# First pass of an encoder layer as a written step list, x loads ahead of weight pieces, and a new cross attention order

### Which function is being tuned?

```python
n1 = rmsnorm(x, g_mix);  proj = n1 @ w_in            # q 512, k 128, v 128, u 512, gates 2048
q, k = rope(rmsnorm(q)), rope(rmsnorm(k))
a = softmax(q k^T / 8) v @ w_attn_up                 # 8 query heads, 2 kv heads, 2048 tokens
p = (pool(u) @ pool_w * pool_scale) @ w_pool_up      # windows 2, 4, 8, 16
h = x + (sig(g_a) * a + sig(g_p) * p) @ w_out
n2 = rmsnorm(h);  xq = n2 @ w_xq;  xk, xv = rmsnorm(mem) @ w_xkv     # 4 heads of 256, 256 memory tokens
h = h + softmax(xq xk^T / 16) xv @ w_xo
h = h + relu(rmsnorm(h) @ w_ff1)**2 @ w_ff2
out = rmsnorm(h)
```

### Which lines change?

`startup` becomes a string of steps, run in order. Four loads of x and two of the rotary tables are issued at the start of SyncE's queue; a weight piece is requested where its step (`wk`, `wq`, `wu`, `wm`, `wf`) stands, that is in GpSimd's queue behind the squares of x ahead of it. Steps: `x` squares a half, `s` sums it, `r` scales it to n1 and loads the half four later, `k v c` are the k and v matmuls and k's rotary part, `q d` those of q, `u` a tile of u, `a` a step of attention, `R` a rotary table, `M` the memory tokens, `wc` the constants, `wb` the query weights for later blocks. Attention steps in `startup` go from seven to eight. In CROSS, the last steps change places. (`Q` is a query projection, `S` scores and exponentials, `N` normalisation, `T` the transposes and a copy, `Phd` probabilities times values and a copy, `Ojn` the output projection of chunk j up to its n-th input.)

```diff
@@ -492,23 +492,22 @@
         def kv_rest(tb, b, bank):
             rope_rest(b, bank(), C_GK, C_GKS, kT[:, tb * 512:tb * 512 + 512], ("kT", tb))
 
+        STARTUP = ("x0 s0 x1 wk r0 wq s1 x2 wu r1 s2 x3 k0 v0 c0 r2 s3 x4 q0 r3 d0 q1 s4 u1 d1 x5 "
+                   "k1 a1 v1 c1 wm R3 a1 q2 r4 u1 s5 d2 a1 x6 r5 q3 u2 wf u1 s6 d3 v2 R2 x7 k2 a1 "
+                   "c2 r6 u2 u1 a1 s7 u1 r7 a1 M0 u2 wc k3 v3 c3 u1 u1 a1 u2 wm wb a1 u1")
+
         def startup(at):
 
             F = [Fm[:, k, :] for k in range(3)]
             cs2 = U[:, 12:16, :].bitcast(F32)
             RA = dict(t=F, tk=[("F", k) for k in range(3)], sq=U[:, 8, :], sqk=("U", 8), cs=cs[:], csk=["cs"], q="cs")
             RB = dict(RA, cs=cs2.rearrange("p (a b) n -> p a (b n)", a=2), csk=[("U", k) for k in range(12, 16)], q="cs2")
-            load_half(0, 0, XB0)
-            load_bg(P_KV)
-            load_half(0, 1, XB0)
-            load_piece()
-            load_rope(0, RA)
-            load_half(0, 2, XB0)
-            load_half(0, 3, XB0)
-            load_piece()
+            for i in range(4):
+                load_half(0, i, XB0)
+                if i == 1:
+                    load_rope(0, RA)
             load_rope(1, RB)
-            w_q, wk_q = piece(P_Q)
-            w_u, wk_u = piece(P_U)
+            w_q, w_u = [], []
             nu = [0]
             hold = {}
 
@@ -516,7 +515,7 @@
                 for _ in range(n):
                     kt = nu[0]
                     nu[0] += 1
-                    u_tile(kt, w_u, wk_u, mbank(), "act" if kt % 4 else "dve")
+                    u_tile(kt, *w_u, mbank(), "act" if kt % 4 else "dve")
 
             def k_mm(tb):
                 hold["b"] = mbank()
@@ -527,80 +526,54 @@
 
             def q_mm(ch):
                 hold["b"] = mbank()
-                rope_mm(ch * 1024, wk_q, w_q, 0, hold["b"], RA)
+                rope_mm(ch * 1024, w_q[1], w_q[0], 0, hold["b"], RA)
 
             def q_rope(ch):
                 rope_rest(hold["b"], mbank(), C_GQ, C_GQS, qb[:, ch, :], ("q", ch), RA)
 
+            def sq(i):
+                sq256(*XB0[i % 4][0:2], 6)
+
+            def rows(i):
+                x, xk, _ = XB0[i % 4]
+                apply256(x, xk, C_GMIX, i % 2, n1_out(i), 6)
+                if i + 4 < 8:
+                    load_half(0, i + 4, XB0)
+
+            def consts():
+                S.dma("pool", lambda e: e.dma_start(out=ident[:], in_=ident_d), "constc", writes=["ident"])
+                S.dma("pool", lambda e: e.dma_start(out=band[:], in_=band_d.rearrange("p (a n) -> p a n", n=144)),
+                      "constc", writes=["band"])
+                S.dma("pool", lambda e: e.dma_start(out=poolw[:], in_=poolw_d.rearrange("p (g d) -> p g d", d=128)),
+                      "constc", writes=["poolw"])
+
+            def w_piece(what):
+                if what == "k":
+                    load_bg(P_KV)
+                elif what == "q":
+                    load_piece()
+                    w_q.extend(piece(P_Q))
+                elif what == "u":
+                    load_piece()
+                    w_u.extend(piece(P_U))
+                elif what == "m":
+                    load_piece()
+                elif what == "f":
+                    release()
+                elif what == "b":
+                    load_bg(P_Q)
+                elif what == "c":
+                    consts()
+
+            do = dict(s=lambda i: stat256(mbank(), i % 2, 6), x=sq, r=rows, k=k_mm, v=lambda tb: v_stage(tb, mbank),
+                      c=k_rope, q=q_mm, d=q_rope, u=u, a=lambda n: [next(at) for _ in range(n)], R=lambda tb: load_rope(tb, RB if tb % 2 else RA),
+                      M=lambda i: mem_load(0))
             ts(nbg[:], vec[:, C_BG:C_BG + 16], -1.0, ALU.mult, ["vec"], ["nbg"])
-            sq256(*XB0[0][0:2], 6)
-            for i in range(8):
-                x, xk, _ = XB0[i % 4]
-                stat256(mbank(), i % 2, 6)
-                if i + 1 < 8:
-                    sq256(*XB0[(i + 1) % 4][0:2], 6)
-
-                def rows(i=i, x=x, xk=xk):
-                    apply256(x, xk, C_GMIX, i % 2, n1_out(i), 6)
-                    if i + 4 < 8:
-                        load_half(0, i + 4, XB0)
-                if i in (0, 1):
-                    rows()
-                elif i in (2, 4, 6):
-                    tb = i // 2 - 1
-                    k_mm(tb)
-                    v_stage(tb, mbank)
-                    k_rope(tb)
-                    rows()
-                    if i == 4:
-                        load_rope(3, RB)
-                        load_piece()
-                        next(at)
-                        u(2)
-                        next(at)
-                    if i == 6:
-                        S.dma("pool", lambda e: e.dma_start(out=ident[:], in_=ident_d), "constc", writes=["ident"])
-                        S.dma("pool", lambda e: e.dma_start(out=band[:], in_=band_d.rearrange("p (a n) -> p a n", n=144)),
-                              "constc", writes=["band"])
-                        S.dma("pool", lambda e: e.dma_start(out=poolw[:], in_=poolw_d.rearrange("p (g d) -> p g d", d=128)),
-                              "constc", writes=["poolw"])
-                        u(2)
-                        next(at)
-                        u(1)
-                elif i == 3:
-                    q_mm(0)
-                    u(1)
-                    q_rope(0)
-                    rows()
-                    q_mm(1)
-                    u(1)
-                    q_rope(1)
-                elif i == 5:
-                    q_mm(2)
-                    u(1)
-                    q_rope(2)
-                    rows()
-                    next(at)
-                    q_mm(3)
-                    release()
-                    u(1)
-                    q_rope(3)
-                    load_rope(2, RA)
-                    next(at)
-                elif i == 7:
-                    u(1)
-                    rows()
-                    mem_load(0)
-                    next(at)
-                    u(2)
-                    load_piece()
-            k_mm(3)
-            v_stage(3, mbank)
-            load_bg(P_Q)
-            u(1)
-            k_rope(3)
-            u(2)
-            next(at)
+            for t in STARTUP.split():
+                if t[0] == "w":
+                    w_piece(t[1])
+                else:
+                    do[t[0]](int(t[1:]))
             u(16 - nu[0])
             release()
 
@@ -789,7 +762,7 @@
                 ts(n2[:, j, :], h[:, j, :], g, ALU.mult, [("h", j), "vec"], [("n2", j)])
 
         CROSS = ("Q0 Q1 Q2 Q3 S00 S01 Q4 Q5 N00 N01 S10 S11 T0 Q6 Q7 N10 N11 P00 P01 S20 S21 T1 S30 S31 N20 N21 "
-                 "P10 P11 T2 N30 N31 O04 P20 P21 O14 T3 O06 O16 O26 P30 P31")
+                 "P10 T2 P11 N30 N31 O04 P20 O14 P21 T3 O26 P30 P31 O16 O06")
 
         class Proj:
```

### Where does the old version spend its time?

The page is one execution under the profiler, slowest core; times in us unless marked ns, Lnnn a source line. Parts: engine busy times, 40 slices in busy tenths (PEclk is TensorE's granted clock), DMA queues, the critical chain, the costliest instruction groups (busy, mean ns, idle before and its releaser), DMA issues.

```text
span 2475.5 us, 36914 instructions; the slowest of 8 cores (2445.7 to 2475.5 us)
## 1 busy us (share of the span) xinstructions
PE 2253.7 (91%) x11545; PEld 953.5 (39%) x11768; DVE 1421.9 (57%) x1928; ACT 1334.5 (54%) x1959; POOL 608.2 (25%) x478
## 2 busy tenths in 40 slices
PE   3878899988998899998899989999999999999897
PEld 1333333334333443344433434334433344334443
DVE  3654457645666567745467545675467646773523
ACT  3676465565654565555455656555565556555421
POOL 2301224221231313211332021331124131322131
PEclk9998999999999999999999999999999999999999
DMA  7565999752234423354525332324422342325342
GB/s 195 106 118 119 206 219 213 196 206 109 103 120 153 162 103 119 111 179 154 170 103 128 120 132 90 114 104 157 146 102 105 127 187 86 104 110 192 123 139 100
DMA packets 51165, 342.25 MB, mean 138 GB/s; under 512 B 5920, under 2 KB 6048, under 8 KB 17568
## 3 DMA queue, kind: packets, MB, share of 16 engines
q1 hardware_dynamic: 44064, 295.23, 33.3%
q0 software_dynamic: 6912, 44.65, 11.9%
HBM read 338.36 MB, written 46.14 MB: 155 GB/s over the span
## 4 chain that ended last, share of the span: by engine, by line
PE 76%; DMA 7%; DVE 6%; issue 5%; ACT 5%; POOL 1%; DVEq 0%; SPq 0%; ACTq 0%; POOLq 0%
PE ps L274 75%; DMA xs<-xH 3%; ACT Fm L288 2%; DMA cs<-rope 2%; DVE h L294 1%; DMA wbuf<-wst 1%; DMA outB<-h 1%; DVE n L294 1%; ACT Fb L288 1%; ACT PT L288 1%; ACT U L302 1%; DVE Fb L291 1%; DVE h L291 1%; POOL U L291 0%; DMA wbg<-wst 0%
## 5 line engine op out<-in xcount | busy, mean ns | idle before, releaser
L274 PE MATMUL ps<-n,wbuf 128*128 128x512 bf16 x3508 | 837.7, 385 | 44.3 <-ACT Fm L288 18.8
L274 PE MATMUL ps<-U,wbuf 128*128 128x512 bf16 (+1 forms) x3370 | 784.0, 378 | 31.3 <-POOL U L291 8.0
L288 ACT ACTIVATE PT<-ps 128x1024 bf16<-128x1024 f32 (+1 forms) x536 | 509.0, 999 | 264.8 <-PE ps L274 229.5
L291 DVE TENSOR_TENSOR Fb<-Fb,PT 128x1024 f32<-128x1024 f32 x427 | 583.5, 1366 | 60.8 <-ACT PT L288 30.3
L274 PEld LDWEIGHTS ps<-n,wbuf 128*128 128x128 bf16 x3616 | 343.7, 99 | 495.4 <-issue 145.5
L274 PEld LDWEIGHTS ps<-U,wbuf 128*128 128x128 bf16 x3456 | 327.0, 98 | 456.0 <-issue 113.1
L291 POOL TENSOR_TENSOR U<-Fm 128x512 bf16<-128x512 f32 x192 | 240.4, 1252 | 768.1 <-ACT Fm L288 323.2
L298 DVE TENSOR_SCALAR Fm<-ps 128x512 f32<-128x512 f32 x128 | 88.3, 690 | 204.9 <-PE ps L274 197.7
L291 DVE TENSOR_TENSOR Fm<-ps,Fm 128x512 f32<-128x512 f32 x128 | 86.6, 688 | 172.1 <-PE ps L274 170.0
L274 PE MATMUL ps<-qb,kT 64*128 64x512 bf16 x1024 | 159.9, 383 | 9.8 <-ACT PT L288 6.0
L291 POOL TENSOR_TENSOR U<-h 128x512 bf16<-128x512 f32 x64 | 76.5, 1197 | 371.9 <-PE ps L274 263.1
(11 more groups left out here) (129 smaller groups left out, 1750.8 us busy)
## 6 DMA issues: line engine op xcount, KB each, us to landing
wbuf<-wsc SPq DMA_DIRECT2D x154, 1024.0 KB, 5.0
wbuf<-wsc SPq DMA_DIRECT2D x56, 768.0 KB, 4.8
wbuf<-wst POOLq DMA_DIRECT2D x33, 1024.0 KB, 14.4
wsc<-wbuf SPq DMA_DIRECT2D x22, 1024.0 KB, 15.6
h<-xB SPq DMA_DIRECT2D x16, 1024.0 KB, 7.9
outB<-h SPq DMA_DIRECT2D x16, 1024.0 KB, 4.3
xs<-xH SPq DMA_DIRECT2D x10, 1024.0 KB, 6.7
cs<-rope SPq DMA_DIRECT2D x13, 512.0 KB, 8.8
```

The source lines that it names most:

```text
L274: S.op("pe", lambda e: e.matmul(out, lhsT=lhsT, rhs=rhs, start=start, stop=stop), reads, writes)
L288: S.op("act", lambda e: e.activation(out=out, in_=in_, func=func, **kw), reads, writes)
L291: S.op(eng, lambda e: e.tensor_tensor(out=out, in0=in0, in1=in1, op=op), reads, writes)
```

### How long did it take before?

| | |
|---|---|
| median of 3 runs | 2480.73 us |
| profiled execution, slowest core | 2477.0 us |
| its span, first to last instruction | 2475.5 us |
| other cores' spans | 2445.7 to 2471.5 us |
| busy TensorE (PE) | 2253.7 us, 91% |
| busy VectorE (DVE) / ScalarE (ACT) / GpSimd (POOL) | 57% / 54% / 25% |
| TensorE's share of the chain that ended last | 76% |
| transfers' share of that chain | 7% |

### What happened to the run time?

Faster: a run takes 1.3% less time than it did.

The changed kernel takes 2443.27 us (median) where the kernel before takes 2480.51 us on the same chip; the ratio is 0.9872, with a 95% interval of 0.985 to 0.9894. Runs in which one die was held at a lower clock are left out of every ratio here. The profiled execution has a span of 2441.3 us on its slowest core (2475.5 before), 34.2 us less; the mean of the eight cores went from 2461.8 to 2431.1 us, 30.7 us less, and that is the number to divide up, as it does not depend on which core happens to be last.

The account below looks back on a forecast made before the run. Transfers were taken to set the start of the first pass, with TensorE 91% busy over the whole; 6 + 5 + 1 = 12 us off the profiled 2477 gave 2465 us, range 2452 to 2478.

Parts of the forecast that it names:

- nothing counted for the cross attention: Cross attention of all eight blocks: 0 us counted; the large wait, 3.21 us ahead of P10, is not touched.
- 0.41 us that the moved matmuls would cover: End of cross attention: the last wait, 0.41 us, should be covered by O16 and O06.
- The feared loss ahead of P30: Cross attention: four matmuls fewer now cover the copy of T3 ahead of P30; no size given.
- Weights of u: First pass: u needs the same bytes, about 10 MB taking some 45 us, so its weights hardly come earlier.
- the 10 us forecast: First pass: with x first, k's and q's matmuls should start some 10 us earlier.
- The work put ahead of u: First pass: second q chunk, a sum and waits of the rotary parts go ahead of u's weights, gaining about 6 us.
- the closer packing: Later in the first pass, TensorE busy 13.75 of 20 us, waiting on short chains; packing may give 5 us.
- the eighth attention step: First pass: one more attention step placed there, to give 1 us.
- The way to a slower kernel: First pass: u's weights, requested behind three squares, land at 55 us instead of 44; everything behind waits, giving 2487 us.

Follow-up runs that it names:

- the middle of the list alone: The kernel before with only T2 moved between P10 and P11 and O14 between P20 and P21 in cross attention; ratio 0.9979 (0.9966 to 0.9991).

### Why was the prediction wrong?

The forecast was 2465 us, 12 us off the profiled 2477, all of it in the first pass, and nothing for the cross attention. It came to 2443.27 us. Two causes made it, of about the same size: in the mean of the eight cores of the profiled executions, the first pass gave 15 us and the new order of the cross attention 11 to 14 us. Averaged over the cores of all the executions that the ratios rest on, the kernel with the new first pass alone was 16.8 us faster (2 executions against 15 of the kernel before), and the one with the new cross attention alone 15.7 us (3 against 15).

- **The step that failed: nothing counted for the cross attention.** The forecast looked at one block's waits and set 0.41 us that the moved matmuls would cover against four matmuls fewer ahead of another copy. With the new order alone, and the first pass as before, the kernel took 0.9921 of the time (0.9897 to 0.9945), and the time from the first block's cross attention to the last fell to 2006.2 us, where four kernels with the old order have 2017.3 to 2020.4 us: 11 to 14 us. The feared loss ahead of P30 did not come: the matmuls of P30 and P31 run without a gap behind the six of O26.

- **Which waits those were.** In each block TensorE, working in order, stood before the output projection until ScalarE had copied the last attention outputs out of PSUM, and before the next matmuls until VectorE had added earlier projections to h. Over eight blocks these took 5.9 and 6.6 us per core. Moving O16 and O06 behind P31 alone cut the first to 2.5 us, and the stretch behind the scores from 246.2 to 241.2 us. Moving only T2 and O14 cut the second to 2.0 us, the stretch to 243.8 us, and gave 4 to 5 us more where one sequence follows the other: the wait there for the attention output fell from 4.89 to 2.41 us. Both together gave 235.8 us. The forecast had read only the waits for copies; those on h stood in the trace too, at 0.68 and 0.62 us in one block.

- **Weights of u: the time came out, the reason did not.** The forecast had u's weights land at some 45 us in both kernels, as the bytes ahead of them are the same, about 10 MB at 182 and 262 GB/s. In the kernel before they landed at 33.7 us (33.5 us in the mean of the cores), and the first u, at 44.91 us, did not wait for them: it stood behind q and k, and these behind the third half of x, which landed at 33.9 us. In the changed kernel the third half of x landed at 16.7 us and u's weights at 44.8 us (45.0 us in the mean), 11 us later than before, and the first u waited for them until 45.07 us. That u starts at 45 us in both is luck. The sum had taken the weights as 5 MB of float32, where the rates count what lands, 2.5 MB of bf16 (1024 KB for a piece of 2 MB); with 7.5 MB the same rates give some 35 us, an estimate from these numbers. k came 11.4 us earlier (37.25 to 25.84 us) and q 7.5 us (43.18 to 35.70 us), near the 10 us forecast. The Trainium skill, in "DMA: Bandwidth & Descriptors", section "Issuing engines are not separate DMA queues", states that transfers issued by different engines run on the same 16 DMA engines and interleave; these times agree with it, x being issued by SyncE and the weights by GpSimd.

- **The work put ahead of u: right in kind, too small.** It was priced at 6 us. The first scores of self attention came 13.9 us earlier in the mean of the cores (64.5 to 50.6 us). A u tile and a v projection, 1.9 and 2.0 us of TensorE, now stand behind them, so the order ahead of them gave some 10 us, an estimate from these numbers. With the new steps but the weights asked for at the start, the first scores came at 61.7 us and the first pass gained 4.6 us; with x loaded first as well, 15.4 us. So x first was worth 10.8 us on top of the new steps. The 4.6 us fit the closer packing and the eighth attention step, priced at 5 and 1 us; neither was measured apart.

- **Neither half alone explains the first pass.** x first with the old steps gained nothing (1.0016, interval 1.0003 to 1.0028): k ran 11 us earlier, then TensorE stood 2.77 us before q and 6.10 us before a u tile that the old order puts right behind the first q, both times for weights, and self attention began at 65.35 us, as before (65.33 us). In the changed kernel the second q chunk, a sum and the next k stand around that first u, and self attention begins at 49.72 us.

- **The way to a slower kernel, u's weights landing at 55 us,** did not come; they released TensorE at 45.07 us, after a wait of 1.58 us.

The 34.2 us of the slowest core are more than 15 and 12. In the mean of the cores' spans it is 30.7 us, of which about 3 us lie between the first and the last cross attention in the profiled execution of the kernel before (2020.4 us against 2017.3 to 2017.9 us in three others with the same cross attention), so they are probably not the change's. The other 3.5 us are the slowest core's distance from the mean (13.7 us before, 10.2 us after). What stays open: that O14 and P21 trade PSUM buffers, and that this shortens the wait for h, was read from the code and not tried by itself (T2 was moved with them); why that order also shortens the wait for the attention output where one sequence follows the other is not known; and the two parts of the new order, 4.4 us each in the mean of the cores over 9 executions, come to less than the 15.7 us of the whole.

### What carries over to other kernels?

Loading one thing first makes another later: here the third half of x landed 17 us earlier and u's weights 11 us later. Where an engine works in order, an early load is worth only the work that can be put ahead of the first operation whose data then come late: move the transfer and the work together, as either alone gave 0 and 4.6 us here, and both 15.4 us. A reordered step in a loop is to be priced by every wait of the stretch behind it, times the passes; waits of mostly 0.4 to 0.7 us, two or three in a block and eight blocks, came to 12.5 us here, not far below the 15 us of the start. For a program on many cores, divide up the mean of the cores at marks in the timelines, not the slowest core's span alone.

### What was not expected of the hardware?

The cores of one execution differ in granted clock and in span although they run the same program: before, the core at 0.986 had a span of 2445.7 us and the slowest, at 0.973, 2475.5 us, a difference about as large as the whole gain. And a wait removed is not always time won: the middle of the list alone took 4.6 us of waiting for h out of the eight stretches, which became only 2.4 us shorter.
